# Masking sparse attention after the exponential on GpSimd in place of a second logit matmul

**Profile.** One profiled execution on the slowest core, in us unless ns is written; L12 is line 12 of the kernel. 1 busy time (PEld: TensorE's weight loads), 2 busy tenths in 40 slices (PEclk: granted clock), 3 DMA queues, 4 the chain that ended last, 5 costly groups with the idle time before them and its releaser, 6 DMA issues.

```text
span 2323.0 us, 30721 instructions; the slowest of 8 cores (2297.5 to 2323.0 us)
## 1 busy us (share of the span) xinstructions
PE 2039.2 (88%) x9472; PEld 876.2 (38%) x9472; DVE 959.3 (41%) x1476; ACT 938.3 (40%) x1782; POOL 381.2 (16%) x499
## 2 busy tenths in 40 slices
PE   2999988888888998989084999999989999999989
PEld 1777441222222222223031444444444444444434
DVE  2886134776685775949910101100641111111111
ACT  3886155566767675766043224612421111111000
POOL 0344541010000000000000100102522121211200
PEclk9999995587988797999587999999999999999999
DMA  8667320000000000000006977244346355363496
GB/s 191 191 192 146 46 30 1 1 1 1 1 1 1 1 1 1 1 1 1 0 1 130 142 109 109 37 73 77 51 74 103 55 82 82 58 106 55 70 201 152
DMA packets 108826, 149.48 MB, mean 64 GB/s; under 512 B 4992, under 2 KB 95360, under 8 KB 104064
## 3 DMA queue, kind: packets, MB, share of 16 engines
q0 software_dynamic: 93120, 90.64, 26.7%
q1 hardware_dynamic: 10656, 47.41, 7.0%
q10 hardware_dynamic: 4896, 9.46, 1.1%
HBM read 229.75 MB, written 8.39 MB: 103 GB/s over the span
## 4 chain that ended last, share of the span: by engine, by line
PE 73%; DVE 9%; DMA 6%; ACT 5%; issue 5%; POOL 2%; DVEq 0%; ACTq 0%; POOLq 0%; SPq 0%
PE ps L314 46%; PE ps L790 7%; PE ps L802 6%; DVE junkb L864 5%; PE ps L902 3%; ACT relu L815 3%; PE ps L917 3%; PE ps L904 2%; PE ps L918 2%; DMA w<-w_in 2%; DMA wkv<-w_in 2%; DMA w<-w_out 2%; PE ps L383 1%; POOL diag L826 1%; DVE xs L523 1%
## 5 line engine op out<-in xcount | busy, mean ns | idle before, releaser
L314 PE MATMUL ps<-hT,w 128*128 128x512 bf16 x2816 | 638.1, 384 | 43.1 <-DMA w<-w_in 36.9
L815 ACT ACTIVATE relu<-ps 128x512 bf16<-128x512 f32 x576 | 341.7, 598 | 225.3 <-PE ps L790 219.1
L864 DVE TENSOR_SCALAR_CACHE_REDUCE junkb<-S,bis 128x512 bf16<-128x512 f32 (+7 forms) x160 | 418.0, 2612 | 20.0 <-DVE bis L868 0.9
L314 PEld LDWEIGHTS ps<-hT,w 128*128 128x128 bf16 x2816 | 278.0, 99 | 383.5 <-issue 60.2
L802 PE MATMUL ps<-relu,diag 128*128 128x512 bf16 x576 | 254.5, 442 | 53.0 <-ACT relu L815 52.7
L790 PE MATMUL ps<-ikT,iqT 64*128 64x512 bf16 x576 | 252.5, 445 | 17.8 <-POOL diag L826 17.8
L1511 ACT ACTIVATE sg<-ps 128x512 f32<-128x512 f32 x96 | 57.2, 597 | 435.0 <-PE ps L314 435.0
L925 ACT ACTIVATE P<-ps 128x512 bf16<-128x512 f32 x288 | 171.5, 596 | 123.3 <-PE ps L904 122.3
L314 PE MATMUL ps<-w,hT 128*128 128x512 bf16 x768 | 171.6, 379 | 0.0
L1527 DVE TENSOR_TENSOR sg<-ps,sg 128x512 f32<-128x512 f32 x64 | 44.3, 692 | 287.1 <-PE ps L314 287.1
L940 POOL TENSOR_TENSOR BT<-osb,rsum 128x512 bf16<-128x512 f32 x16 | 20.3, 1266 | 829.5 <-ACT rsum L935 829.5
(11 more groups left out here) (198 smaller groups left out, 2030.3 us busy)
## 6 DMA issues: line engine op xcount, KB each, us to landing
w<-w_in POOLq DMA_DIRECT2D x28, 2048.0 KB, 16.4
x<-xall SPq DMA_DIRECT2D x32, 1024.0 KB, 5.9
w<-w_mkv POOLq DMA_DIRECT2D x4, 2048.0 KB, 20.1
xo<-xown SPq DMA_DIRECT2D x32, 256.0 KB, 7.3
w<-w_out POOLq DMA_DIRECT2D x4, 2048.0 KB, 24.5
y<-ot ACTq DMA_DIRECT2D x32, 256.0 KB, 6.8
wbr<-w_b POOLq DMA_DIRECT2D x4, 1024.0 KB, 20.3
wbr<-w_m POOLq DMA_DIRECT2D x4, 1024.0 KB, 20.4
```

What stands on the lines that cost most here:

```text
L314: i = e.matmul(self.bank(b)[:, 0:n], lhsT=lhs(k), rhs=rhs(k), start=(k == 0), stop=(k == kc - 1))
L815: e.activation(out=self.relu[n % 4], in_=self.bank(self.banks.of(("prod", i, n))), func=AF.Relu).then_inc(self.ACT.mark("relu", i, n), 1)
L864: e.tensor_scalar(out=self.junkb[:, 0:nk], in0=Sv, scalar1=mid, scalar2=0.0, op0=ALU.is_ge, op1=ALU.add, accum_out=cnt).then_inc(DVE.mark( ...
```

**Starting point.**

- time, median of 3 runs: 2335.12 us (2324.93 to 2546.36)
- the profiled execution: its time, its span on the slowest core: 2324.56 us, 2323.0 us
- spans of the 8 cores: 2297.5 to 2323.0 us
- TensorE matmuls busy: 2039.2 us (88%)
- VectorE busy: 959.3 us (41%)
- ScalarE busy: 938.3 us (40%)
- GpSimd busy: 381.2 us (16%)
- second logit matmul (L904): 288 of them, 116.5 us busy, 404 ns each
- mean granted TensorE clock on this core: 0.915

**Computes.**

```python
rel   = relu(einsum('bthd,bsd->bths', iqb, ik) * IDX_DIM ** -0.5)   # 16 indexer heads
score = einsum('bth,bths->bts', iwb, rel)
score = where(causal, score, -inf)
_, sel = top_k(score, 256)                     # 256 keys for each query
logits = einsum('btngd,btsnd->btngs', qg, k_sel) * B_HEAD_DIM ** -0.5   # 8 heads, 2 kv heads
p = softmax(where(valid, logits, -inf))
o = einsum('btngs,btsnd->btngd', p, v_sel)
```

**Modification.** The mask is no longer added to the logits. VectorE writes 1 where the score reaches the threshold and 0 elsewhere; TensorE transposes it as before. The logit is one matmul. ScalarE takes the exponential of the unmasked logits, and a new GpSimd instruction multiplies P in place by the mask, repeated over the four heads. The two matmuls with P wait for GpSimd in place of ScalarE. All else, buffers and order too, stays.

```diff
-            e.tensor_scalar(out=self.negc[...], in0=S[...], scalar1=thr, scalar2=-30000.0, op0=ALU.is_lt, op1=ALU.mult)
+            e.tensor_scalar(out=self.keep[...], in0=S[...], scalar1=thr, scalar2=None, op0=ALU.is_ge)
...
     def pe_logit(self, e, i, n):
...
-        e.matmul(lg4, lhsT=self.kT[...], rhs=self.qT[...], start=True, stop=False)
-        e.wait_ge(*self.DVE.at("negmT", i, kt // 8))
-        e.matmul(lg4, lhsT=self.ident, rhs=self.negmT[:, kt, :].unsqueeze(1).to_broadcast([128, 4, 128]), start=False, stop=True).then_inc(self.PE.mark("logit", i, n), 1)
+        e.matmul(lg4, lhsT=self.kT[...], rhs=self.qT[...], start=True, stop=True).then_inc(self.PE.mark("logit", i, n), 1)
...
     def pe_att(self, e, i, n):
...
-        e.wait_ge(*self.ACT.at("P", i, n))
+        e.wait_ge(*self.POOL.at("Pm", i, n))
         e.matmul(self.bank(5), lhsT=self.Vt[...], rhs=self.Pb[n % 4], ...)
         e.matmul(self.bank(6), lhsT=self.ones, rhs=self.Pb[n % 4], ...)
...
+    def pool_p(self, e, i, n):
+        kvh, kt = self.att_steps(i)[n]
+        e.wait_ge(*self.ACT.at("P", i, n))
+        e.wait_ge(*self.DVE.at("keepT", i, kt // 8))
+        p4 = self.Pb[n % 4].rearrange("p (h t) -> p h t", h=4)
+        e.tensor_tensor(out=p4, in0=p4, in1=self.keepT[:, kt, :].unsqueeze(1).to_broadcast([128, 4, 128]), op=ALU.mult).then_inc(self.POOL.mark("Pm", i, n), 1)
...
     def pool_dsa(self, e):
         for kind, i, n in self.dsa_order():
             if kind == "prod0":
                 self.pool_diag(e, i)
+            elif kind == "att":
+                self.pool_p(e, i, n)
             elif kind == "fin":
                 self.pool_fin(e, i, n)
```

More of the change, by code:

```diff
@@ L191, in plan @@
         self.diag = [m.tile(f"diag{i}", [16, 128], BF16) for i in range(2)]
-        self.negmT = m.tile("negmT", [32, 128], BF16)
+        self.keepT = m.tile("keepT", [32, 128], BF16)
         self.Sb.append(m.tile("S1", [SEQ], F32))
@@ L196, in plan @@
         self.Pb = [m.tile(f"P{i}", [512], BF16) for i in range(4)]
-        self.negc = m.tile("negc", [1024], BF16)
+        self.keep = m.tile("keep", [1024], BF16)
         self.lmin = m.tile("lmin", [512], F32)
@@ L818, in act_score @@
         if i >= 2:
-            e.wait_ge(*self.DVE.at("negc", i - 2, (4 * (i - 1) + 7) // 8 - 1))
+            e.wait_ge(*self.DVE.at("keep", i - 2, (4 * (i - 1) + 7) // 8 - 1))
         e.wait_ge(*(self.PE.at("masked", i) if c == i else self.PE.at("wsum", i, 16 * c + 15)))
@@ L876, in dve_bis @@
                 e.wait_ge(*self.PE.at("mT", i, c8 - 1))
-            e.tensor_scalar(out=self.negc[:, 0:n8 * 128], in0=S[:, c8 * 1024:c8 * 1024 + n8 * 128], scalar1=thr, scalar2=-30000.0, op0=ALU.is_lt, op1=ALU.mult).then_inc(DVE.mark("negc", i, c8), 1)
+            e.tensor_scalar(out=self.keep[:, 0:n8 * 128], in0=S[:, c8 * 1024:c8 * 1024 + n8 * 128], scalar1=thr, scalar2=None, op0=ALU.is_ge).then_inc(DVE.mark("keep", i, c8), 1)
             e.wait_ge(*self.PE.at("mT", i, c8))
@@ L882, in dve_bis @@
             pb = self.bank_bf(self.banks.of(("mT", i, c8)))
-            e.tensor_copy(out=self.negmT[:, c8 * 8:c8 * 8 + n8, :], in_=pb[:, 0:n8 * 128].rearrange("p (c t) -> p c t", c=n8)).then_inc(DVE.mark("negmT", i, c8), 1)
+            e.tensor_copy(out=self.keepT[:, c8 * 8:c8 * 8 + n8, :], in_=pb[:, 0:n8 * 128].rearrange("p (c t) -> p c t", c=n8)).then_inc(DVE.mark("keepT", i, c8), 1)
     def pe_mask(self, e, i, c8):
         n8 = min(8, 4 * (i + 1) - c8 * 8)
-        b, before = self.banks.take(("mT", i, c8), (self.DVE, "negmT", i, c8), 3 + c8 % 2)
+        b, before = self.banks.take(("mT", i, c8), (self.DVE, "keepT", i, c8), 3 + c8 % 2)
         if before:
             e.wait_ge(*before[0].at(*before[1:]))
-        e.wait_ge(*self.DVE.at("negc", i, c8))
+        e.wait_ge(*self.DVE.at("keep", i, c8))
         pb = self.bank_bf(b)
         for t8 in range(n8):
-            m = e.transpose(out=pb[:, t8 * 128:(t8 + 1) * 128], in_=self.negc[:, t8 * 128:(t8 + 1) * 128], identity=self.ident)
+            m = e.transpose(out=pb[:, t8 * 128:(t8 + 1) * 128], in_=self.keep[:, t8 * 128:(t8 + 1) * 128], identity=self.ident)
         m.then_inc(self.PE.mark("mT", i, c8), 1)
@@ L901, in pe_logit @@
         lg4 = self.bank(b).rearrange("p (h t) -> p h t", h=4)
-        e.matmul(lg4, lhsT=self.kT[:, kvh, kt * 128:(kt + 1) * 128], rhs=self.qT[:, 4 * kvh:4 * kvh + 4, i * 128:(i + 1) * 128], start=True, stop=False)
-        e.wait_ge(*self.DVE.at("negmT", i, kt // 8))
-        e.matmul(lg4, lhsT=self.ident, rhs=self.negmT[:, kt, :].unsqueeze(1).to_broadcast([128, 4, 128]), start=False, stop=True).then_inc(self.PE.mark("logit", i, n), 1)
+        e.matmul(lg4, lhsT=self.kT[:, kvh, kt * 128:(kt + 1) * 128], rhs=self.qT[:, 4 * kvh:4 * kvh + 4, i * 128:(i + 1) * 128], start=True, stop=True).then_inc(self.PE.mark("logit", i, n), 1)
     def pe_att(self, e, i, n):
```

**After the run.** Slower: a run takes 10.9% more time than it did.

The changed kernel takes 2582.84 us (median of 4 runs, 2572.80 to 2599.48) against 2332.34 us before (median of 4; 2329.56 us for the three that the ratio goes by): a ratio of 1.1093, 95% interval 1.1011 to 1.1175, some 255 us slower. The prediction was 2395 us. In some executions, of the kernel before too, one die of the chip runs longer at a lower clock; the ratios and times further down leave these out, which leaves two executions of the removal alone and one of the kernel with P read one step later, both without a ratio, and the latter's trace, taken in a slightly disturbed execution, is used only beside others that say the same.

What follows compares the result with a forecast made beforehand. The prediction took the stage to be bound by a loop through TensorE, ScalarE and TensorE again, not one full engine. Terms of 35, 8 and 30 us sum to 73 us, less overlap noise: 2395 us, between 2345 and 2435 us.

Steps and rivals of the forecast that it cites:

- The change takes one matmul, 0.22 us of TensorE's time, from each of 288 steps.: All attention steps: one logit matmul fewer, so TensorE arrives 0.22 us sooner at the wait for the multiply.
- The net is 0.2 us over blocks 0 to 5, 168 steps: 35 us.: Interleaved steps: multiply and handovers need 1.35 us against 1.23 us slack; 0.3 us wait, partly regained by ScalarE working ahead.
- The one step that the prediction read: Interleaved attention step: the exponential ends at 931.74 and P is first read at 932.97, a slack of 1.23 us.
- The prediction named this case: Three or four indexer steps between: TensorE waits more than 0.3 us, as the exponential queues behind the last ReLU.
- GpSimd already runs the same shape and types in 1154 ns.: New multiply on GpSimd: priced from an existing product of two bf16 tiles of 128x512, 1154 ns.
- At the 16 head-group ends GpSimd's normalization stands ahead of the next multiply: 8 us.: Head-group ends: the next multiply queues behind GpSimd's normalization, 8 us over 16 ends.
- Block 7's attention: 0.5 us more a step, 30 us over 64 steps.: Block 7's attention alone: two steps become a loop of 2.9 us instead of 1.91 us, 30 us in all.
- Block 6's attention runs beside block 7's bisection and has room.: Block 6's attention, beside block 7's bisection: nothing of the added wait there reaches the end.
- The sum is 73 us, less what noise in the overlap gives back: about 2395 us.: Whole kernel: losses of 35, 8 and 30 us sum to 73 us, reduced for overlap noise to about 2395 us.
- The rival, that the interleaved steps hide the multiply: Interleaved steps keep the removed matmuls' 37 us, paying for block 7: 2330 us; chance of within 2% 0.27.

**Why the prediction was wrong.**

**The main cause.** TensorE's granted clock fell. In the stretch where attention and indexer are interleaved it went from 0.85 to 0.55, and that stretch took 200 of the some 250 us lost: TensorE's matmuls are busy 207 us longer there, and its readers of P wait only 17.4 us for GpSimd. Two causes were measured alone. Taking the second logit matmul away, with nothing in its place (so that no key is masked), already makes the kernel 96 to 115 us slower (2423.57 and 2442.59 us against 2327.76), and the clock of the stretch falls to 0.60. Putting the GpSimd multiply between the exponential and its readers, with a matmul of zeros in the old one's place and the clock at 0.84, costs 152 us (ratio 1.0653). The sum is 248 to 267 us; the change measured 255. In the interleaved stretch the two cost 114 and 90 us, and the change 200. That the sums agree doesn't make the second cost the same in both kernels: with the second matmul kept, the stretch holds 55.7 us of waits for GpSimd; without it 17.4 us, and the clock is lower still, 0.55 against 0.60 for the removal alone.

**"The change takes one matmul, 0.22 us of TensorE's time, from each of 288 steps."** This step failed, and in its sign. The prediction booked the removed matmul as a gain and took every duration at the clock of the trace before. What the runs showed in its place: without that matmul TensorE spent most of the stretch at 1.2 instead of 2.4 GHz, and the indexer's matmuls, untouched by the diff, took 581 to 589 ns in the changed kernel instead of 442 to 445. Three runs show that the wait for GpSimd isn't what holds the clock down. Without any GpSimd multiply the clock falls all the same (0.60). With P read one step later, which leaves no wait for GpSimd in that stretch, it is at 0.60. With three useless matmuls added in front of each wait it is 0.89, and the kernel is some 100 us faster than without them (2482.22 to 2484.76 us against 2572.80 to 2599.48). The Trainium skill, in TensorE: Matmul & The Clock Gate, section "What's actually happening", says that "the default state is throttled, and activity releases the throttle"; the second half agrees with these traces, 0.55 in the interleaved stretch after the change and 0.89 with added matmuls, and the first half no run here shows.

**Why less work costs the clock** is shown only in part. With the second matmul gone and a burst of 48 useless matmuls to lift the clock, the steps of attention and indexer held the full clock for 28 us on the slowest core, lost it behind a pause of 1.49 us at the end of a head group, and then stayed at 0.50 from 540 to 680 us. The kernel before loses it at such pauses too and is back within some 30 us. Why the way back takes so much longer without the second matmul stays open.

**The warning stood in the trace of before.** There too the stage began at half the clock (0.50 from 360 to 440 us) and reached 0.83 from 460 us on, some 45 us after attention steps had joined the indexer steps. The stage had both levels before anything was changed, so that a duration from it held for one level only. The prediction read the durations and not the clock beside them.

**"The net is 0.2 us over blocks 0 to 5, 168 steps: 35 us."** The wait for the multiply is real, but it lies in other steps than the one it was priced by, and the size is off by more than half: with the multiply added and the clock kept up by a matmul of zeros, the interleaved stretch lost 90 us, 0.54 us a step, 55.7 us of it as waits for GpSimd. The one step that the prediction read had two indexer steps in it and a slack of 1.23 us; the median step of that kind loses nothing (2.15 us with and without the multiply). With three, the exponential comes behind the last ReLU, P is read 1.5 us after it ends, and the median step grows from 3.09 to 3.87 us. The prediction named this case and put no price of its own on it.

**"GpSimd already runs the same shape and types in 1154 ns."** Right: 1153 ns.

**"At the 16 head-group ends GpSimd's normalization stands ahead of the next multiply: 8 us."** This term wasn't measured alone. In the interleaved stretch of the changed kernel no wait for GpSimd is longer than 1.5 us; in the middle of block 7's attention TensorE waits 4.40 us for GpSimd at such an end, where it waited 2.16 us for ScalarE before, and behind that pause the clock is at 0.50 for a while (1440 to 1450 us).

**"Block 7's attention: 0.5 us more a step, 30 us over 64 steps."** The loop was right: two steps took 3.05 us where 2.9 was forecast. The stretch lost 43 us, with the clock at 0.81 in place of 0.92, and 46 us where the multiply ran with the zero matmul.

**"Block 6's attention runs beside block 7's bisection and has room."** Nearly right: its readers of P wait 37.4 us for GpSimd, and yet the bisection grew by only 8 us, by VectorE's own operations (below).

**"The sum is 73 us, less what noise in the overlap gives back: about 2395 us."** The sum gives 2408 us; the 13 us taken off had no row behind them.

**The rival, that the interleaved steps hide the multiply,** came nearest where P was also read one step later and the zero matmul was kept: 2384.21 us, still some 55 us above before, 34 of them in the interleaved stretch.

**What to carry to other kernels.**

Before taking work off TensorE, look at its granted clock in that stage: where it already moves between its two levels, less work can leave it at the lower one, as here, and all its matmuls there pay. Read not only where the clock falls but how soon it comes back. Test it in one run that removes the work and puts nothing in its place, or adds useless matmuls. And read a new hand-over in a loop of engines at the step where the producer comes last, not at a step with slack: what counts is the time from the producer's end to the reader.

**What the runs showed that was not expected.**

Useless matmuls made a kernel faster: 864 of them took some 100 us off.

Cores that run one program on like data part by their clocks: without the second matmul and with two bursts, core 1 took 2302.9 us at a mean clock of 0.899, core 5 2432.9 us at 0.839. What decides it on a core stays open.

GpSimd's multiply slows one small VectorE operation of the bisection; with the second logit matmul taken away and no multiply put in, it takes 232 ns, about as before. Groups of before and of after, VectorE (count | busy us, mean ns):

```profile
L868 DVE SCALAR_TENSOR_TENSOR bis<-bis,wtab 128x1 f32<-128x1 f32 x160 | 36.6, 228 | 17.1 <-DVE bis L866 0.7
```

```profile
L868 DVE SCALAR_TENSOR_TENSOR bis<-bis,wtab 128x1 f32<-128x1 f32 x160 | 57.2, 357 | 17.1 <-DVE bis L866 0.7
```

It reads two data operands beside its scalar; its neighbour, with one data operand, stays at 214 ns, and the long counts of 4096 scores at 4479 ns. In the timeline of the kernel with the multiply and a matmul of zeros, such an operation starts at 1002.71, inside a multiply, and ends at 1003.66, just when the multiply does (1003.65). The Trainium skill, in GPSIMD Engine Reference, section "1. Specifications", names contention between the two engines for VectorE instructions "with two SBUF inputs"; this trace agrees, 228 to 357 ns.
